# One-hot gate products on TensorE: one f32 product against two products in the rounded format

**Trace summary.** One profiled execution on the slowest core, in us unless ns is written; L12 is line 12 of the kernel. 1 busy time (PEld: TensorE's weight loads), 2 busy tenths in 40 slices (PEclk: granted clock), 3 DMA queues, 4 the chain that ended last, 5 costly groups with the idle time before them and its releaser, 6 DMA issues.

```text
span 2480.6 us, 45948 instructions
## 1 busy us (share of the span) xinstructions
PE 2420.5 (98%) x13442; PEld 2091.1 (84%) x13442; DVE 1775.9 (72%) x2813; ACT 1311.1 (53%) x2483; POOL 824.0 (33%) x648
## 2 busy tenths in 40 slices
PE   7999899999999999999999999999999999999998
PEld 7899887897888888888888888888888888888886
DVE  5567987755866565999968888888666666666666
ACT  5456544234554554444466666666555555555555
POOL 0000554530000001989888888888400000000000
PEclk9999999999999999999999999999999999999999
DMA  7665544224656556655565555555555555556654
GB/s 213 186 187 154 161 137 136 69 68 119 180 194 211 196 157 185 186 175 177 172 186 182 164 163 163 162 166 161 169 194 193 193 191 193 195 198 213 216 193 161
DMA packets 303346, 429.11 MB, mean 173 GB/s; under 512 B 27061, under 2 KB 234407, under 8 KB 302375
## 3 DMA queue, kind: packets, MB, share of 16 engines
q1 hardware_dynamic: 303271, 428.12, 55.2%
HBM read 423.82 MB, written 4.19 MB: 173 GB/s over the span
## 4 chain that ended last, share of the span: by engine, by line
PE 48%; POOL 4%; issue 2%; DVE 0%; ACT 0%; POOLq 0%; DVEq 0%; ACTq 0%
PE PS L476 12%; PE PS L889 9%; PE PS L891 9%; PE PS L890 9%; PE PS L478 6%; POOL w_lo L1383 4%; PE PS L853 2%; PE PS L475 0%; ACT big L991 0%; POOLq L1381 0%; DVE big L2073 0%; ACT L998 0%; DVE raw L1947 0%; DVEq L98 0%; POOLq L1378 0%
## 5 line engine op out<-in xcount | busy, mean ns | idle before, releaser
L476 PE MATMUL PS<-act_both,w_hi 128*128 128x512 f32 x2720 | 963.8, 399 | 10.5 <-POOL w_lo L1383 7.9
L1397 DVE TENSOR_TENSOR w_lo<-raw,w_hi 128x512 fp32r<-128x512 f32 x1064 | 725.8, 711 | 217.8 <-ACT w_hi L917 215.2
L1383 POOL TENSOR_TENSOR w_lo<-raw,w_hi 128x512 fp32r<-128x512 f32 x512 | 663.9, 1310 | 560.3 <-ACT w_hi L1198 540.8
L917 ACT ACTIVATE w_hi<-raw 128x512 fp32r<-128x512 f32 x1064 | 636.1, 624 | 359.0 <-PE PS L524 151.0
L478 PE MATMUL PS<-act_both,w_lo 128*128 128x256 f32 x2550 | 713.7, 280 | 0.0
L476 PEld LDWEIGHTS PS<-act_both,w_hi 128*128 128x128 f32 x2720 | 506.7, 188 | 126.5 <-POOL w_lo L1383 11.9
L478 PEld LDWEIGHTS PS<-act_both,w_lo 128*128 128x128 f32 x2550 | 481.8, 189 | 2.7
L1198 ACT ACTIVATE w_hi<-raw 128x512 fp32r<-128x512 f32 x512 | 314.9, 630 | 257.8 <-PE PS L478 128.2
L889 PE MATMUL PS<-w_hi,act_both 128*128 128x512 f32 x1024 | 398.7, 389 | 1.7 <-DVE w_lo L1397 1.7
L891 PE MATMUL PS<-w_hi,act_both 128*128 128x512 f32 x1024 | 398.6, 389 | 0.0
L890 PE MATMUL PS<-w_lo,act_both 128*128 128x512 f32 x1024 | 398.6, 389 | 0.0
(11 more groups left out here) (281 smaller groups left out, 2484.4 us busy)
## 6 DMA issues: line engine op xcount, KB each, us to landing
raw<-in_peer_u SPq DMA_DIRECT2D x1024, 128.0 KB, 2.6
raw<-in_peer_v SPq DMA_DIRECT2D x256, 512.0 KB, 4.3
raw<-in_w_in SPq DMA_DIRECT2D x180, 512.0 KB, 3.7
raw<-in_w_out SPq DMA_DIRECT2D x32, 512.0 KB, 3.9
raw<-in_peer_w_q SPq DMA_DIRECT2D x128, 128.0 KB, 3.1
raw<-in_w_ret_branch SPq DMA_DIRECT2D x16, 512.0 KB, 3.7
raw<-in_w_rwkv_branch SPq DMA_DIRECT2D x16, 512.0 KB, 3.7
big<-in_x SPq DMA_DIRECT2D x2, 1024.0 KB, 5.8
```

Source lines behind the costliest of these rows:

```text
L476: last = pe.matmul(PS[:, bank, :], wh, act_both[:, kc, :, :].rearrange("p w n -> p (w n)"), start=start, stop=stop)
L917: act.activation(w_hi[:, slot % 2, hh * 512:(hh + 1) * 512], raw[:, slot, hh * 512:(hh + 1) * 512], ACT.Copy).then_inc(S["unit_hi"], 1)
L1383: pool.tensor_tensor(w_lo[:, k % 2, cols].rearrange("p (c s i) -> p c s i", c=4, s=4), u_part(k, 4 * hh, 4), w_hi[:, k % 2, cols].bitcast( ...
L1397: dve.tensor_tensor(w_lo[:, slot % 2, cols], raw[:, slot, cols], w_hi[:, slot % 2, cols].bitcast(f32), ALU.subtract).then_inc(S["unit_spli ...
```

**Old kernel.**

- time, median of 3 runs: 2486.78 us (2486.68 to 2487.99)
- time of the profiled execution: 2482.58 us
- its span: 2480.6 us
- TensorE busy: 2420.5 us, 98%
- VectorE busy: 1775.9 us, 72%
- ScalarE busy: 1311.1 us, 53%
- GpSimd busy: 824.0 us, 33%

**Task.**

```python
    experts = e1 * PEER_NKEYS + e2
    gates = jax.nn.softmax(top, axis=-1).astype(u.dtype)
    ...
        ue = jnp.take(expert_u, eb, axis=0)
        act = jax.nn.gelu(jnp.einsum('nhkd,nd->nhk', ue, xb), approximate=False) * gb
        return jnp.einsum('nhk,nhkd->nd', act, jnp.take(expert_v, eb, axis=0))
```

**Change tried.** The gate of a pick is split once into a high part in the rounded format (`gate_hi`) and the ratio of the rest to it (`gate_rest`). VectorE now writes the one-hot rows of `e1` with one operation per token that compares and multiplies with the high gate (`hot_hi`), and ScalarE scales these rows by the ratio into `hot_lo`. All one-hot matrices are in the rounded format, in a tile of their own in the place of `inv`. TensorE makes two products per token, with the high and with the low rows, and adds them in PSUM.

```diff
@@ -118,7 +118,9 @@
         extra = sb("extra", [P, 1024])
         onehot2 = sb("onehot2", [P, 512])
         small = sb("small", [P, 76])
-        inv = sb("inv", [P, 4, 1024])
+        with nc.sbuf_tensor("inv", [P, 4, 1024], f32) as inv:
+            pass
+        hot = sb("hot", [P, 4, 1024], f32r)
         PS = ctx.enter_context(nc.psum_tensor("PS", [P, 8, 512], f32))
         x1_dram = nc.dram_tensor("x1_scratch", [TOK, DM], f32, kind="Internal").ap()
 
@@ -253,9 +255,10 @@
         keysT = flat(Z(73, 74))
         SC = [flat(Z(74 + 8 * t, 82 + 8 * t)).rearrange("p (j k) -> p j k", k=P) for t in range(2)]
         eg = extra[:, 0:768].rearrange("p (w n) -> p w n", w=3)
-        hotA = cst[:, S1MASK:S1MASK + 1024].rearrange("p (n e) -> p n e", n=8)
-        hotB = [cst[:, S1MASK + 1024:S1MASK + 1536].rearrange("p (n e) -> p n e", n=4),
-                onehot2[:, :].rearrange("p (n e) -> p n e", n=4)]
+        hot_hi = hot[:, 0, :].rearrange("p (n e) -> p n e", n=8)
+        hot_lo = hot[:, 1, :].rearrange("p (n e) -> p n e", n=8)
+        hotB = [hot[:, 2, 512 * par:512 * par + 512].rearrange("p (n e) -> p n e", n=4) for par in range(2)]
+        gate_hi, gate_rest, gate_div = hot[:, 3, 0:256], cst[:, S1MASK:S1MASK + 256], cst[:, S1MASK + 256:S1MASK + 512]
         late_out = [cst[:, SIN:SIN + TOK], extra[:, 768:1024]]
 
         def normed_views(src, dst, nth, w):
@@ -850,8 +853,9 @@
                 pe.wait_ge(S[f"hot{par}"], 2 * i + 2)
                 wait_past(pe, S[f"gated{par}"], i)
                 for t in range(4):
-                    last = pe.matmul(PS[:, 6 + par, t * P:(t + 1) * P], hotB[par][:, t, :], hotA[:, 4 * par + t, :],
-                                     start=True, stop=True)
+                    out = PS[:, 6 + par, t * P:(t + 1) * P]
+                    pe.matmul(out, hotB[par][:, t, :], hot_hi[:, 4 * par + t, :], start=True, stop=False)
+                    last = pe.matmul(out, hotB[par][:, t, :], hot_lo[:, 4 * par + t, :], start=False, stop=True)
                 last.then_inc(S[f"g_mm{par}"], 1)
 
             def u_blocks(it, turn=None):
@@ -1220,8 +1224,8 @@
 
                 act.wait_ge(S[f"hot{par}"], 2 * i + 1)
                 for t in range(4):
-                    row = hotA[:, 4 * par + t, :]
-                    last = act.activation(row, row, ACT.Copy, scale=eg[:, 2, ds(i * 8 + (4 * par + t), 1)])
+                    last = act.activation(hot_lo[:, 4 * par + t, :], hot_hi[:, 4 * par + t, :].bitcast(f32), ACT.Copy,
+                                          scale=gate_rest[:, ds(i * 8 + (4 * par + t), 1)])
                 last.then_inc(S[f"hot{par}"], 1)
 
             def u_blocks(it):
@@ -1254,7 +1258,7 @@
                 act.activation(big[:, 94 + tt, 0:P], big[:, 94 + tt, 0:P], ACT.Exp).then_inc(S["gexp"], 1)
             with act.Fori(EXP_AT, GATE_AT) as it:
                 u_blocks(it)
-            act.wait_ge(S["eg_done"], 2)
+            act.wait_ge(S["eg_done"], 3)
             u_turn(0)
             u_turn(1)
             with act.Fori(2, GATE_TURNS) as i:
@@ -1973,8 +1977,10 @@
                 dve.tensor_tensor(hotB[par], bc(iota_ps, 4), bc(eg[:, 1, ds(i * 8 + 4 * par, 4)], P, 2), ALU.is_equal)
 
             def hot_e1(i, par):
-                dve.tensor_tensor(hotA[:, 4 * par:4 * par + 4, :], bc(iota_ps, 4), bc(eg[:, 0, ds(i * 8 + 4 * par, 4)], P, 2),
-                                  ALU.is_equal).then_inc(S[f"hot{par}"], 1)
+                for t in range(4):
+                    at = ds(i * 8 + (4 * par + t), 1)
+                    last = dve.tensor_scalar(hot_hi[:, 4 * par + t, :], iota_ps, eg[:, 0, at], gate_hi[:, at].bitcast(f32), ALU.is_equal, ALU.mult)
+                last.then_inc(S[f"hot{par}"], 1)
 
             def gate_turn(i):
 
@@ -2011,6 +2017,12 @@
             dve.tensor_copy(eg[:, 0:2, :], half(6)).then_inc(S["eg_done"], 1)
             dve.tensor_copy(eg[:, 2, :], PS[:, 7, 0:256]).then_inc(S["eg_done"], 1)
             dve.wait_ge(S["eg_done"], 2)
+            link(dve.tensor_copy(gate_hi, eg[:, 2, :]))
+            dve.tensor_tensor(gate_rest, eg[:, 2, :], gate_hi.bitcast(f32), ALU.subtract)
+            link(dve.tensor_scalar(gate_div, gate_hi.bitcast(f32), 1e-30, None, ALU.max))
+            link(dve.reciprocal(gate_div, gate_div))
+            dve.tensor_tensor(gate_rest, gate_rest, gate_div, ALU.mult).then_inc(S["eg_done"], 1)
+            dve.wait_ge(S["eg_done"], 3)
             turns = 4 * (GATE_AT - PICKED_AT - 1)
             for n in range(turns):
                 u_step(4 * PICKED_AT + 4 + n)
```

**After the run.** New time over old: 1.0049, so close to no change.

The changed kernel takes 2498.75 us (median of 5 runs, 2498.3 to 2499.72) against 2486.68 us (median of 5 as well), 12.1 us or 0.49% more: the ratio is 1.0049, with a 95% interval of 1.0034 to 1.0063.

The account below looks back on a forecast made before the run. TensorE, busy for all 407 us of the gate stretch, was taken as the bound. With likeliest no saving on its products and VectorE's extra work fitting its idle time, the forecast was 2485 us, range 2460 to 2510.

Parts of the forecast that it names:

- prediction of no change: Whole kernel: about the same time, 2485 us forecast, given a chance of 0.42 against 0.28 faster and 0.30 slower.
- The price of a short product: Gate stretch, TensorE: eight rounded products cost what eight f32 records cost, 0.89 us per half turn, as weight loads limit both.
- the 26 us that a count of streamed columns promises: Gate stretch, TensorE: if streamed columns set the price, eight products cost 0.48 us, saving 26 us; chance of faster 0.28.
- The strongest way to the other side: Gate stretch: rounded products run as two records each, 57 us more, kernel 2544 us; chance of slower 0.30.
- VectorE's narrow compares: Gate stretch: four narrow compares replace one, 0.55 us more per half turn, fitting VectorE's 1.1 us idle without delaying TensorE.
- The split of the gates: Ahead of the gate stretch, VectorE: five operations on 256 columns, once, at most five times 0.53 us.
- The pace of the stream: Gate stretch, TensorE: the 512- and 256-column products around the gate products got no term of their own.

**Why the prediction of no change was wrong.**

**The main cause.** The change made the kernel 12.1 us slower (2498.75 against 2486.68 us) through two things that have nothing to do with the price of the gate products. Five operations that split the gates, ahead of the gate stretch, stop TensorE once: added alone to the kernel before, they gave 2491.4 us against 2487.23, with 4.1 us of idle time on TensorE and a granted clock of 0.91 over the next 20 us. And with the new place of the one-hot rows TensorE's weight stream goes about 1.6% slower through the whole gate stretch: with the one-hot matrices moved alone, still f32, a half turn (the products of four tokens and the piece of the stream up to the next ones) took 6.55 us in place of 6.44, and the kernel 2490.34 us against 2486.13. By the traces, 1.6% of 407 us is about 6.5 us, and the idle time and the clock cost up to 5.8 us; together they are the 12 us. The changed kernel with f32 products and the one-hot matrices in their old places took 2490.49 us, 8 us less than with the change whole, and kept only the first loss.

By the medians the two losses taken alone add up to less, 4.2 + 4.2 = 8.4 us. Part of this is the clock, whose mean over the span differs between executions of one kernel. At an equal mean of 0.997, nine executions with only the streamed rows moved have a median of 2490.71 us, against 2483.88 and 2484.37 us for two of the kernel before beside them, about 6.6 us more; at 0.995, six with the split alone have 2492.1 us against 2488.24 for five of the kernel before, 3.9 us more. That is 10.5 us; the changed kernel, with a mean of 0.995 in all five executions but taken in another session, lies 10.5 us above the same 2488.24. These groups are small, and with the matrices moved alone two of eleven executions (2485.81 and 2486.72 us) lie among those of the kernel before.

**The price of a short product: right.** The prediction held it likelier that two rounded products on 128 columns cost what one f32 product costs, because each loads 128x128 weights and the loads are as long. They came every 0.11 us, as the f32 records had, and from the first product to the 256-column product behind the group it took 1.12 us before and after. With the weights cut to 64 columns, and 128 columns still streaming, they came every 0.06 us and the kernel took 2468.96 us. So the 26 us that a count of streamed columns promises were not to be had with full weights. The Trainium skill, "TensorE: Matmul & The Clock Gate", section "LDWEIGHTS (loading the stationary operand)", puts a weight load at the number of its columns divided by 1.2 in ns, by which I estimate 107 ns for 128 columns and 53 ns for 64. The products' spacing of 0.11 and 0.06 us is near these; the records of the loads themselves last longer, 191 and 134 ns. On the same page the section "Back-to-back issue gap" of the Trainium skill has about 81 ns for each product of a sustained stream on 128 columns. For the rounded format this trace shows 0.11 us, so here the measurement decides.

**The strongest way to the other side: did not happen.** It was that a short rounded product runs as two records, which would have cost 57 us. The trace has one record for each.

**VectorE's narrow compares: right in the outcome.** The prediction put them at 0.55 us more per half turn and held that this fits. The four took about 1.3 us in place of 0.65 us, and VectorE rose from 336 to 387 us in a stretch of 407, yet TensorE had no gap, and with these compares kept and the one-hot matrices in their old places the half turn was 6.44 us.

**The split of the gates: the first step that failed.** The prediction sized the five operations at five times 0.53 us at most, 2.65 us, from one operation of that width that reads PSUM, and took no loss from them. They held VectorE for 6.0 us: one subtract took 1.41 us, one maximum 1.39 and the reciprocal 1.75. And it did not ask what stands behind VectorE at that moment. VectorE transposes the blocks of the stream and adds up the sums that ScalarE's GELU waits for; ScalarE's high parts come behind the GELU, GpSimd's low parts behind those, and TensorE needs both. So 6.0 us on VectorE became 4.0 us on TensorE, and TensorE paid again through the clock when it came back.

**The pace of the stream: the second step, a term put at nothing.** The prediction priced the operations that the change touches and took the 512- and 256-column products around them as given. With TensorE busy for the whole of the stretch, their pace was the larger term by the traces: a pair of them took about 0.347 us from start to start before and 0.353 after, and some 15 such pairs in a half turn make nearly all of the difference between 6.44 and 6.55 us. For f32 products it is shown in both directions that the pace goes with the place of the operands: in the new place it was slow under VectorE's old work and under its new work, in the old places fast under both. With rounded products in the new place and VectorE's old work it was slow too; rounded products in the old places were not run. Moving only the matrices that are loaded as weights changed nothing (2484.81 us, 6.44 us); moving only the streamed rows did it (2491.6 us, 6.54 us). Nor is the slower pace a new delay: the kernel before has it too, 0.353 us a pair, where its stream runs without gate products, and what it lost with the new place is the faster pace that it had between them.

**The range.** The measured time lies inside the stated range of 2460 to 2510 us, but that is luck: neither of the two losses was among the terms of the prediction.

**What stays open.** Why the place of a streamed operand sets the pace of products that do not read it was not found. With the old place and f32 products ScalarE still wrote its scaled rows into the new tile and the pace was fast, so these writes alone do not slow it; TensorE's read, ScalarE's read and VectorE's write of the moved rows were not tried apart. The place is also not enough by itself: with weights of 64 columns and the rows in the new place the pairs ran at the fast pace, 0.347 us.

**What to carry to other kernels.**

Before trading a long-format product for several short ones, compare the weight columns and not only the streamed columns: for a rounded 128x128 one-hot product they set the price. A one-time preparation on an engine that feeds the bottleneck is paid at the bottleneck, so look at what that engine should have been doing, and add what the clock takes after the gap. When an engine without gaps gets slower, count its instructions in equal windows and compare the pace of the ones that the change did not touch; moving a buffer can be the cause, and it can be tried alone.

**What was not expected of the hardware.**

The stream of 512- and 256-column products has two paces, about 0.347 and 0.353 us for a pair, at the same granted clock of 1.00 and without a wait, and in each trace the half turns kept to one of them through the gate stretch. The place of an operand of the short products in between went with the choice.

On VectorE, a subtract of 128x256 f32 with both inputs outside PSUM took 1.41 us and, three operations on, a multiply of the same shape 0.42 us. GpSimd worked during the first and stood idle during the second. The trace of the kernel before has both cases in one line, a multiply of that shape, two at a time, first with GpSimd at work and then with GpSimd idle:

```profile
484.95 2.77 DVE L1733 TENSOR_TENSOR big<-big 128x256 f32<-128x256 f32 x2
553.22 0.75 DVE L1733 TENSOR_TENSOR big<-big 128x256 f32<-128x256 f32 x2
```

The six that GpSimd's work overlapped took 0.91 to 1.49 us, the two others 0.42 us each. The reciprocal is another matter: it took 1.75 us also where GpSimd was idle.
